# Attention in a one-core transformer kernel: the probabilities are scaled by ScalarE instead of VectorE

### Which function is being tuned?

```python
def block_attention(q, k, v):
    b, h, lq, dq = q.shape            # h = 8 heads, lq = 1024 queries, dq = 192
    n = lq // MLA_QBLOCK              # blocks of 128 queries
    qb = jnp.moveaxis(q.reshape(b, h, n, MLA_QBLOCK, dq), 2, 0)
    scale = dq ** -0.5
    def one(qi):
        s = jnp.einsum('bhqd,bhkd->bhqk', qi, k).astype(F32) * scale
        p = jax.nn.softmax(s, axis=-1)      # over 1280 keys
        return jnp.einsum('bhqk,bhkd->bhqd', p.astype(v.dtype), v)
    o = lax.map(one, qb)
    return jnp.moveaxis(o, 0, 2).reshape(b, h, lq, v.shape[-1])
```

### What was edited?

The multiplication of `p` by one over the sum is taken from VectorE and given to ScalarE, as an activation `Copy` with the column of `stats` as its scale. VectorE keeps the reciprocal. Both move in the order: ScalarE multiplies in n = 1, right behind `pt_hi` of that unit and ahead of `v_hi` and the preparing steps; VectorE's reciprocal goes from n = 1 to n = 0, behind `pt_lo` (and `v_lo`) and ahead of the preparing steps.

```diff
@@ scalar
+        def normal(h, t):
+            act.wait_ge(inv_set, h * QT + (t + 1))
+            act.activation(p[:, t % 2, :], p[:, t % 2, :], ACT.Copy, scale=stats[:, INV, t:t + 1]
+                           ).then_inc(normed, 1)
+
...
                             exponential(h, t + 1)
                         elif follows:
                             exponential(h + 1, 0)
+                    if n == 1:
+                        if t + 1 < QT:
+                            normal(h, t + 1)
+                        elif follows:
+                            normal(h + 1, 0)
                     if unit in V_UNITS:
...
         exponential(0, 0)
+        normal(0, 0)
         heads(act, body)
@@ vector
         def normal(h, t):
             dve.wait_ge(p_set, h * QT + (t + 1))
             dve.reciprocal(stats[:, INV, t:t + 1], stats[:, SUM, t:t + 1]).then_inc(inv_set, 1)
-            dve.wait_ge(inv_set, h * QT + (t + 1))
-            dve.tensor_scalar(p[:, t % 2, :], p[:, t % 2, :], stats[:, INV, t:t + 1], None, ALU.mult
-                              ).then_inc(normed, 1)
...
-                    if n == 1:
+                    if n == 0:
                         if t + 1 < QT:
                             normal(h, t + 1)
```

### What did one profiled run look like?

One profiled execution on the slowest core, in us unless ns is written; L12 is line 12 of the kernel. 1 busy time (PEld: TensorE's weight loads), 2 busy tenths in 40 slices (PEclk: granted clock), 3 DMA queues, 4 the chain that ended last, 5 costly groups with the idle time before them and its releaser, 6 DMA issues. The chain is left out here.

```text
span 3564.5 us, 50069 instructions
## 1 busy us (share of the span) xinstructions
PE 3302.4 (93%) x18422; PEld 2781.6 (78%) x18422; DVE 2259.7 (63%) x2915; ACT 1002.5 (28%) x1504; POOL 1005.5 (28%) x555
## 2 busy tenths in 40 slices
PE   5989999997979999999998669999998799999998
PEld 3889978886868888888887548877887688888886
DVE  7976078888356666666666436666564556666666
ACT  4111245544141111111110434544442311112111
POOL 1322155553222222222220132222121323323331
PEclk8999999998989999999999879999999899999999
DMA  5558110002211111111110200000002111111111
GB/s 200 189 181 287 60 70 1 1 1 79 89 54 36 41 35 35 35 41 41 35 35 0 80 13 5 6 6 6 6 13 81 51 48 47 47 47 53 47 42 59
DMA packets 64253, 196.27 MB, mean 55 GB/s; under 512 B 7680, under 2 KB 20864, under 8 KB 62848
## 3 DMA queue, kind: packets, MB, share of 16 engines
q1 hardware_dynamic: 47280, 163.96, 13.9%
q10 hardware_dynamic: 16848, 30.56, 2.5%
HBM read 175.62 MB, written 18.87 MB: 55 GB/s over the span
## 5 line engine op out<-in xcount | busy, mean ns | idle before, releaser
L1407 DVE SCALAR_TENSOR_TENSOR resid<-ps,mod,resid 128x512 f32<-128x512 f32 (+1 forms) x880 | 601.5, 697 | 473.6 <-PE ps L1303 473.3
L1310 PE MATMUL ps<-hf_hi,up_hi 128*128 128x512 f32 (+1 forms) x1760 | 653.4, 371 | 31.2 <-DVE hf_lo L285 11.2
L1310 PE MATMUL ps<-hf_lo,up_hi 128*128 128x512 f32 (+1 forms) x1760 | 652.4, 371 | 0.0
L1310 PE MATMUL ps<-hf_hi,up_lo 128*128 128x512 f32 (+1 forms) x1760 | 650.8, 370 | 0.0
L1278 POOL TENSOR_SCALAR up_hi<-up_raw 128x1024 fp32r<-128x1024 f32 x88 | 94.6, 1076 | 1160.6 <-PE ps L1310 1099.4
L1310 PEld LDWEIGHTS ps<-hf_hi,up_hi 128*128 128x128 f32 x1760 | 335.1, 190 | 88.0 <-issue 22.1
L1310 PEld LDWEIGHTS ps<-hf_hi,up_lo 128*128 128x128 f32 x1760 | 334.3, 190 | 56.6
L1310 PEld LDWEIGHTS ps<-hf_lo,up_hi 128*128 128x128 f32 x1760 | 335.2, 190 | 51.8
L1303 PE MATMUL ps<-act_hi,dn_hi 128*128 128x512 f32 (+1 forms) x880 | 333.0, 378 | 18.6 <-DVE act_lo L1428 16.1
L1359 ACT ACTIVATE conv<-ps,conv_w 128x1280 f32<-128x1280 f32 (+1 forms) x88 | 115.6, 1314 | 803.7 <-PE ps L1310 803.5
L1303 PE MATMUL ps<-act_lo,dn_hi 128*128 128x512 f32 (+1 forms) x880 | 326.6, 371 | 0.0
(11 more groups left out here) (239 smaller groups left out, 6904.4 us busy)
## 6 DMA issues: line engine op xcount, KB each, us to landing
up_raw<-in_up SPq DMA_DIRECT2D x88, 512.0 KB, 3.6
adaw_ring<-in_adaw SPq DMA_DIRECT2D x80, 512.0 KB, 4.0
dn_raw<-in_dn SPq DMA_DIRECT2D x44, 512.0 KB, 3.6
vr<-vr_out ACTq DMA_DIRECT2D x80, 128.0 KB, 3.3
adaw_first<-in_adaw SPq DMA_DIRECT2D x16, 512.0 KB, 22.0
wvr_raw<-in_wvr SPq DMA_DIRECT2D x8, 1024.0 KB, 6.9
x<-in_xT ACTq DMA_DIRECT2D x8, 640.0 KB, 16.8
r<-vr ACTq DMA_DIRECT2D x10, 512.0 KB, 3.9
```

What stands on the lines that cost most here:

```text
L1310: mm = pe.matmul(c.psf[:, at:at + w], a[:, half, k, :], b[:, k, t:t + w], start=(k == 0 and a is up_hi and b is h_hi), stop=(k == KD - 1 a ...
L1407: dve.scalar_tensor_tensor(resid[:, m, t:t + w], c.ps[:, 6 + j % 2, 0:w], c.mod[:, gate + m, cond[t]:cond[t] + 1], resid[:, m, t:t + w], A ...
```

### What were the times without the change?

| | |
|---|---|
| median of 3 runs | 3567.8 us (3559.92 to 3569.34) |
| the profiled execution | 3566.26 us |
| its span, first to last instruction | 3564.5 us |
| the stretch of the attention loop, 2130 to 2705 us of the span | 575 us |
| PE / DVE / ACT / POOL busy in that stretch | 530 / 366 / 266 / 121 us |

### Faster or slower?

About level: a run takes 0.23% more time than it did.

The changed kernel takes 3574.3 us against 3566.6 (medians of 20 runs each). The ratio is 1.0023, with an interval of 1.0016 to 1.0030: slower by 0.23%, 7.7 us, where 3579 had been forecast. It lies in the forecast range of 3562 to 3596, and under the 0.3% from which the prediction counted a change as seen. Timed again beside other kernels the ratio was 1.0020 (1.0011 to 1.0029).

A forecast was written before the change was run, and what follows sets the result against it. The prediction took TensorE, plus what it waits for, to bound the attention loop. Its terms, 6.0 + 8.1 + 0 - 4.0 + 1.1 = +11.2 us, put on the median of 3567.8, gave 3579.0 us, range 3562 to 3596.

The forecast's parts named there:

- A: Values pieces in u1 and u2: multiplication ahead of the first v_hi delays TensorE, net 0.75 us in 8 heads, +6.0 us.
- B: k_sum reading of u9: held behind the reciprocal, which awaits the exponential; 1.15 us in each of 7 heads, +8.1 us.
- C: u13 to u18: the turn of u15 loses its wait, but values waits the gain off; 0, between -3 and +3 us.
- D: Squares ahead of u23: GpSimd's addition no longer overlaps VectorE's multiplication, wait falls 2.21 to 1.64 us; -4.0 us.
- E: The ends: first turn waits for the first multiplication, last head's u15 and u21 turns come later; together +1.1 us.
- R1: Clock stays up behind the shorter wait of u23, giving 12 to 18 us back, 3561 to 3567 us; chance 0.21.
- R2: Clock falls at the new waits in u10 or u16: 3600 us, or 3590 in half the heads; chance 0.15.
- R3: VectorE's time counts after all: less work there empties the waits for pt_lo, 3545 us; chance 0.07.
- R4: A or B is covered by something missed, and the kernel stays at 3567 to 3573 us; chance 0.09.

The follow-up runs named there:

- v_first: The changed kernel with ScalarE rounding the values piece (v_hi) ahead of multiplying, not behind it; 3565.2 us, ratio 1.0003 to the kernel before.
- no_multiply: The changed kernel without the multiplication on either engine, the reciprocal staying in its new place, so its output differs; 3562.5 us, ratio 0.9998.
- squares_alone: The kernel before with VectorE's multiplication of u22 put behind the low part of the turned queries, off GpSimd's addition; 3563.6 us, ratio 0.9990.
- recip_alone: The kernel before with only the reciprocal moved to n = 0, the multiplication still on VectorE in n = 1; 3576.0 us, ratio 1.0030.
- mixed: The changed kernel with v_first's order, and the reciprocal behind the preparing steps in u9 and u15 only; 3557.3 us, ratio 0.9970.
- mixed_add_first: The kernel mixed with GpSimd adding the squares ahead of rounding q_turn, not behind it; 3532.3 us, ratio 0.9902.

### Why was the prediction right, and where a step was off?

The steps, by the head in us, from the rows above and those of before:

| step | forecast | measured | how |
|---|---|---|---|
| A, values pieces | +0.75 | +0.87 | v_first and no_multiply, 72.71 to 71.85 and 71.83 |
| B, `k_sum` of u9 | +1.15 | +1.18 | u7 (L1798) to u10 (L1802): 2371.35 to 2378.82 before, 2521.94 to 2530.59 after |
| C, u10 to the 19th product of `values` | 0 | -0.15 | 2378.82 to 2401.61 before, 2530.59 to 2553.23 after |
| D, squares | -0.57 | -0.57 | u20 to u23: 9.24 and 8.67 |
| sum | +1.33 | +1.42 | the head; the four rows add to 1.33 |

**A** was right in its place, TensorE waiting about 1.0 us ahead of the second values product (7.4 us in all 8 heads, with one of 0.57 and one of 0.83 among them), and a little small. From the turn of u2 to that product it is 1.63 us (2505.47 to 2507.10) for 0.44 before (2503.85 to 2504.29), 1.19 more where 1.15 was forecast; and from there to the turn of u3 1.26 (to 2508.36) for 1.57, so 0.31 came back instead of 0.41. The multiplication took 1.377 us in the mean, for 1.35:

```profile
L1961 ACT ACTIVATE p<-p,stats 128x1280 f32<-128x1280 f32 x64 | 88.1, 1377 | 4.7 <-DVE stats L2068 4.7
```

**B** and **D** came to within 0.03 us. **C** was right in its trade, the wait of u15 gone and waits of 0.95 and 0.18 us ahead of `values` in its place. The first had been put at 1.4. The first product of `values` before, and after it the loading (PEld) of the weights for the scores of u16 with the change:

```profile
2546.08 0.36 PE L1872 MATMUL ps<-pt_hi,v_hi 128*128 128x256 f32 x1
...
2548.71 0.19 PEld L1843 LDWEIGHTS ps<-k_hi,q_hi 128*128 128x128 f32 x1 [0.33 <-ACT p L1955]
```

From the turn of u16 to the first product it was 1.16 us before (from 2544.92) and is 2.62 now (2548.01 to 2550.63), 1.46 more, so the lateness was sized well. But 0.35 of it passed earlier, where the scores wait for the exponential, a wait that the prediction did not have, and the row, which counts idle time alone, shows 0.95 of the rest. **E**: the first turn waits 0.62 us for 0.16, and in the last head the turns of u15 and u21 wait 1.11 and 2.91 us instead of 0.80 and 2.43, so 0.31 and 0.48 more where 0.2 to 0.4 each was forecast; together 1.25 for 1.1.

**The sum** is where the size was off, 11.2 us for 7.7. The terms by themselves come to 7 x 1.42, and 0.6 for A in the last head, whose turns of u1 and u4 are 7.96 us apart for 7.35, and 1.25 for E: 11.8. So the missing 4.1 us lie outside the terms, and the profiles point to what the sum took as unchanged, the clock's falls behind u23. Over six heads, the time above six times the shortest is 15.7 us in the profile before and 13.2 and 11.4 in the two after. That is 2 to 4 us less, though the jumps of the loop are part of it. Rival R1 had this direction. Its reason, that a wait of 1.6 us instead of 2.2 keeps the clock up, is neither shown nor excluded. The clock stayed up in 1 and 3 of the four heads of the changed kernel's two profiles and in 14 of 32 over all kernels with waits of 1.3 to 1.6 us, against 2 of 8 with 2.2 us; but in none of the four of squares_alone. And the shorter wait need not be all of it, since recip_alone, with the old wait of 2.2 us and new waits earlier in the head, also comes out 2.5 us better than its head says. No run separates these.

**The other rivals.** R2 did not happen: TensorE waits 1.39 us in u10, and the heads with it are as short as 72.71 us. R3 falls by recip_alone and no_multiply; in the changed kernel the waits for `pt_lo` went from 11.0 to 6.9 us ahead of turns and from 8.3 to 7.9 ahead of `values`, and did not empty. VectorE is tight in a few units only, and there the reciprocal's new place takes more than the multiplication's leaving gives; mixed and mixed_add_first show what was to be had. R4 did not happen: both waits, A's and B's, are there in full.

The change lies within 0.3%, on which 0.49 stood, the largest of the three chances. The single number, 3579, would have counted as slower, and the measured one does not by that bound.

### What carries over to other kernels?

When work moves to another engine, price what stands behind it in both queues and not the busy time: here eight multiplications of ScalarE in a head cost no more than one late rounding, 0.88 us, and a reciprocal of 0.15 us that waits in order cost 1.89 us a head. Ask of each moved instruction what it waits for in its new place, and who is queued behind it; put it ahead of steps that wait for the same engine anyway and behind those that do not. And the wait that the change was not about, GpSimd's rounding ahead of an addition that TensorE needs, was worth three times as much as the change cost, 25.9 us by one swap of two instructions.

### What did the runs show of the hardware?

Of the heads without a jump of the loop, the granted clock fell in 24 of 40 behind a TensorE wait of 1.3 to 2.2 us that is followed by eight products of one column, in none of 12 behind one of 0.22 us or less with the same products, and in no trace behind the wait of up to 1.39 us in u10, which ordinary products follow. Where it fell, a head mostly took 1.4 to 1.9 us more. In the kernel before this was so behind 2417.62 (1.5 us more):

```profile
2417.50:2422.50 5.00, 4.88 (x29) 4.88 (x30) 2.75 (x4) 0.47 (x2) 2.92 (x4) 0.68 0.00 0
2422.50:2427.50 5.00, 5.00 (x38) 4.69 (x37) 0.69 (x1) 2.27 (x5) 0.00 (x0) 0.98 0.00 0
```

The fall behind 2565.66, which the prediction took as its measure (0.60 and 0.71 in two windows), was one of the long ones: from there to the sums of u20 it is 65.10 us (to 2630.76) for 62.05, 3.05 more, near the 3.45 given as the most.

An activation of 1280 columns in SBUF took 1.274 us without an operand from a column and 1.377 us with one. The Trainium skill, in "ScalarE: Activation LUTs", section "What ACT_TABLE_LOAD costs", has about 93 ns for such an operand; the trace agrees, with 103 (1.377 - 1.274).
